# Down projection of a transformer block: pairs of output tiles as seven quarter products over the first eight contraction blocks

**Profile.** One profiled execution on the slowest core, in us unless ns is written; L12 is line 12 of the kernel. 1 busy time (PEld: TensorE's weight loads), 2 busy tenths in 40 slices (PEclk: granted clock), 3 DMA queues, 4 the chain that ended last, 5 costly groups with the idle time before them and its releaser, 6 DMA issues.

```text
span 1361.6 us, 24460 instructions
## 1 busy us (share of the span) xinstructions
PE 1344.5 (99%) x9730; PEld 1148.4 (84%) x9730; DVE 830.0 (61%) x1069; ACT 702.2 (52%) x1236; POOL 811.4 (60%) x601
## 2 busy tenths in 40 slices
PE   9999999999999999999999999999999999999998
PEld 6888787778889898988888887788888878999987
DVE  5135465466466887885545947344279857777732
ACT  4245566464357566665322578466473525445543
POOL 7643332563376876766655647854268846666782
PEclk9999999999999999999999999999999999999999
DMA  6332221221140223233333212200023222333322
GB/s 228 124 124 77 78 78 47 94 93 62 33 185 32 94 93 109 93 109 108 108 108 109 94 64 93 78 4 4 19 78 124 95 91 94 109 97 105 103 98 78
DMA packets 34517, 122.94 MB, mean 90 GB/s; under 512 B 3824, under 2 KB 4336, under 8 KB 34288
## 3 DMA queue, kind: packets, MB, share of 16 engines
q1 hardware_dynamic: 33696, 119.31, 25.8%
q10 hardware_dynamic: 720, 2.20, 0.5%
HBM read 119.40 MB, written 2.10 MB: 89 GB/s over the span
## 4 chain that ended last, share of the span: by engine, by line
PE 86%; DVE 4%; POOL 3%; issue 3%; ACT 2%; DMA 1%; SPq 0%; POOLq 0%; ACTq 0%; DVEq 0%
PE ps L627 13%; PE ps L628 13%; PE ps L629 13%; PE ps L1524 3%; PE ps L1526 3%; PE ps L1525 3%; POOL w_lo L2401 2%; PE ps L1035 2%; PE ps L1037 2%; PE ps L1036 2%; PE ps L1592 1%; PE ps L1593 1%; PE ps L1594 1%; PE ps L769 1%; PE ps L756 1%
## 5 line engine op out<-in xcount | busy, mean ns | idle before, releaser
L2401 POOL TENSOR_TENSOR w_lo<-stage,w_hi 128x512 fp32r<-128x512 f32 x346 | 511.1, 1502 | 329.8 <-ACT w_hi L1623 324.9
L1623 ACT ACTIVATE w_hi<-stage 128x512 fp32r<-128x512 f32 x312 | 178.8, 623 | 120.4 <-DMA stage<-w 105.2
L627 PE MATMUL ps<-x_hi,w_lo 128*128 128x512 f32 x536 | 213.2, 398 | 0.1
L628 PE MATMUL ps<-x_lo,w_hi 128*128 128x512 f32 x536 | 208.9, 390 | 0.0
L629 PE MATMUL ps<-x_hi,w_hi 128*128 128x512 f32 x536 | 208.8, 390 | 0.0
L627 PEld LDWEIGHTS ps<-x_hi,w_lo 128*128 128x128 f32 x536 | 100.7, 188 | 24.5 <-issue 2.6
L629 PEld LDWEIGHTS ps<-x_hi,w_hi 128*128 128x128 f32 x536 | 100.6, 188 | 21.2
L628 PEld LDWEIGHTS ps<-x_lo,w_hi 128*128 128x128 f32 x536 | 100.7, 188 | 20.7 <-issue 1.0
L2604 POOL TENSOR_TENSOR w_lo<-stage,w_hi 128x512 fp32r<-128x512 f32 x44 | 75.3, 1742 | 54.3 <-DVE s_val L3396 54.3
L2457 POOL TENSOR_TENSOR w_lo<-stage,w_hi 128x512 fp32r<-128x512 f32 x32 | 55.3, 1757 | 34.3 <-DVE us_val L3001 34.3
L2708 DVE TENSOR_TENSOR_SCAN ps<-ps,self_one 128x512 f32<-128x512 f32 (+1 forms) x64 | 49.1, 813 | 26.2 <-ACT ps L1685 26.2
(11 more groups left out here) (557 smaller groups left out, 3834.5 us busy)
## 6 DMA issues: line engine op xcount, KB each, us to landing
stage<-w SPq DMA_DIRECT2D x210, 512.0 KB, 3.5
extra_stage<-w SPq DMA_DIRECT2D x6, 512.0 KB, 6.4
H<-xT SPq DMA_DIRECT2D x3, 512.0 KB, 8.3
mem<-memT SPq DMA_DIRECT2D x2, 512.0 KB, 10.5
pool_n<-pool_count ACTq DMA_DIRECT2D x1, 1024.0 KB, 5.6
outT<-outs SPq DMA_DIRECT2D x4, 256.0 KB, 2.0
outT<-outs SPq DMA_DIRECT2D x2, 384.0 KB, 2.7
stage<-w SPq DMA_DIRECT2D x2, 256.0 KB, 3.5
```

The costliest lines, as they stand in the source:

```text
L627: pe.matmul(out, wl, hi(k), start=first, stop=False)
L628: pe.matmul(out, wh, lo(k), start=False, stop=False)
L1623: act.activation(unit_hi(b)[:, cols], unit_stage(b)[:, cols], ACT.Copy).then_inc(whi_made, 1)
L2401: pool.tensor_tensor(unit_lo(b)[:, cols], unit_stage(b)[:, cols], unit_hi(b)[:, cols].bitcast(F32), ALU.subtract).then_inc(wlo_made, 1)
```

**Timings so far.**

| what | value |
|---|---|
| median of three runs | 1363.48 us |
| the profiled execution's own time | 1363.32 us |
| its span in the trace | 1361.6 us |
| TensorE matmul busy | 1344.5 us (99%) |
| VectorE, ScalarE, GpSimd busy | 830.0 (61%), 702.2 (52%), 811.4 us (60%) |
| first and last matmul of down tiles 0 to 6 | 640.5 and 745.0 us |
| tile 7, in halves | 745.4 to 763.3 us |
| granted TensorE clock | 1.00 throughout these stretches |
| VectorE busy from 620.0 to 640.5 us | 9.63 of 20.50 us |
| VectorE busy in one down tile (654 to 669 us) | 7.15 of 15.00 us |

**Computes.**

```python
D_MODEL = 1024   # D_FF = 2816, 22 blocks of 128
def conv_ffn(h, w_up, conv_w, conv_b, w_down):
    u = h @ w_up
    ch = u.shape[-1]
    u = lax.conv_general_dilated(u, conv_w, window_strides=(1,), padding=((CONV_W - 1, 0),),
                                 dimension_numbers=('NWC', 'WIO', 'NWC'), feature_group_count=ch) + conv_b
    g, val = jnp.split(u, 2, axis=-1)
    return (jax.nn.gelu(g) * val) @ w_down
...
        h = layer_norm(DN_ALPHA * h + conv_ffn(h, ffn_up[layer], ffn_conv[layer], ffn_conv_b[layer], ffn_down[layer]),
                       ln_g[layer, 2], ln_b[layer, 2])
```

**Patch.** The first eight blocks of tiles 0 to 5 are computed in three pairs by the seven quarter products that the up projection uses; the other 14 blocks of each tile run first, plainly, in banks 0 to 3. The quarter products gather in banks 4 to 7. VectorE makes the sums of quarters of the finished activations (dt, four tiles of 128x1024), their low parts, the sums of weight quarters of each pair (ds), the addition of the shared product, and the addition of the quarter results to Y. The weight units of a pair are stored in another order: both tiles' second units, both third units, then both first units. Tile 6 stays whole, tile 7 stays in halves.

```diff
+        mean_g = at("mean_g", [P, 3, P], A0 + 96.5)
+        dt_hi = [at(f"dt_hi{n}", [P, QB, HS], 48 + 8 * n, F32R) for n in range(4)]
+        dt_lo = [at(f"dt_lo{n}", [P, QB, HS], 52 + 8 * n, F32R) for n in range(4)]
+        dt_val = [at(f"dt_val{n}", [P, QB, HS], kb) for n, kb in enumerate((24, 28, A0 + 88, A0 + 92))]
+        DS_AT = (24, 28, 101.5)
+        ds_hi = [at(f"ds_hi{n}", [P, UNIT // 2], kb, F32R) for n, kb in enumerate(DS_AT)]
+        ds_lo = [at(f"ds_lo{n}", [P, UNIT // 2], kb + 2, F32R) for n, kb in enumerate(DS_AT)]
+        ds_val = [at(f"ds_val{n}", [P, UNIT // 2], kb + 2) for n, kb in enumerate(DS_AT)]
+        down_e = at("down_e", [P, HS], 113.5)
...
-            def up_pair(p):
-
-                n, b = UP_SEVENTHS.index(p), U0["up"] + 2 * p
+            def seven_products(n, b, rows, t_his, t_los, s_his, s_los):
+
...
+            def up_pair(p):
+                pe.wait_ge(ff_conv, UP_BANKS + 2 * p - 2)
+                seven_products(UP_SEVENTHS.index(p), U0["up"] + 2 * p, (x_hi, x_lo), ut_hi, ut_lo, us_hi, us_lo)
...
-            pe.wait_ge(ff_conv, UP_BANKS + 2 * FFB - 3)
-            down_tile(0, U0["down"], 0, first=True)
-            pe.wait_ge(ff_conv, UP_BANKS + 2 * FFB)
-            pe.wait_ge(evac, EV0["down"] + CREDIT)
-            down_tile(1, U0["down"] + DOWN_UNITS, 1)
-            for t in range(2, KB - 1):
-                pe.wait_ge(y_made, t + (BEFORE["y_made"]["down"] + CREDIT - 1))
-                down_tile(t, U0["down"] + DOWN_UNITS * t, t % 2)
+            def down_rest(t, u, c, first=False):
+
+                o = 8 * (c - 1)
+                product(ps[:, down_bank(t), :], u, u % RING, lambda k: f_hi[:, 8 * c + k, :], lambda k: f_lo[:, 8 * c + k, :],
+                        (lambda k: (ff_made, 8 * c + k + 3)) if first else None,
+                        blocks=min(8, FFB - 8 * c), k0=o, last_k=FFB - 9)
+
+            def down_pair(p):
+
+                u = U0["down"] + 6 * p
+                if p == 0:
+                    pe.wait_ge(ff_conv, UP_BANKS + 2 * FFB - 3)
+                if p == 1:
+                    pe.wait_ge(ff_conv, UP_BANKS + 2 * FFB)
+                if p == 2:
+                    pe.wait_ge(y_made, BEFORE["y_made"]["down"] + CREDIT + 2)
+                down_rest(2 * p, u, 1, first=p == 0)
+                if p == 0:
+                    pe.wait_ge(ff_conv, UP_BANKS + 2 * FFB - 2)
+                    pe.wait_ge(evac, EV0["down"] + CREDIT)
+                down_rest(2 * p + 1, u + 1, 1)
+                down_rest(2 * p, u + 2, 2, first=p == 0)
+                down_rest(2 * p + 1, u + 3, 2)
+                if p:
+                    pe.wait_ge(y_made, BEFORE["y_made"]["down"] + CREDIT + 2 * p)
+                seven_products(SEVENTHS + p, u + 4, (f_hi, f_lo), dt_hi, dt_lo, ds_hi, ds_lo)
+
+            for p in range(DOWN_PAIRS):
+                down_pair(p)
+            pe.wait_ge(y_made, BEFORE["y_made"]["down"] + CREDIT + KB - 3)
+            down_tile(KB - 2, U0["down"] + DOWN_UNITS * (KB - 2), 0)
...
-            act.dma_start(levels[:], const[:, C0["levels"]:C0["scan"]].rearrange("p (l n) -> p l n", n=HB)).then_inc(levels_in_s, 16)
-            act.dma_start(scan_keep[:], const[:, C0["scan"]:CONST]).then_inc(levels_in_s, 16)
+            for n in range(4):
+                act.wait_ge(t_made_s, 4 + n + 1)
+                act.activation(dt_hi[n][:], dt_val[n][:], ACT.Copy).then_inc(t_hi_s, 1)
...
-            for k in range(KB - 1):
-                for c in range(DOWN_UNITS):
-                    if c == DOWN_UNITS - 1:
-                        down_square(k, slice(0, SEQ), k)
-                    split_hi(U0["down"] + DOWN_UNITS * k + c + AHEAD)
+            def down_sum_hi(p, n):
+                act.wait_ge(st_sum_s, 4 * (SEVENTHS + p) + (1, 3, 4)[n])
+                act.activation(ds_hi[n][:], ds_val[n][:], ACT.Copy).then_inc(st_hi_s, 1)
+
+            def down_copy(p, n):
+
+                to, of = ((UX1, UX0), (UY0, UX1), (UY1, UY0), (None, UE))[n]
+                act.wait_ge(st_done_s, 4 * (SEVENTHS + p) + (1, 3, 4, 2)[n])
+                act.activation(down_e[:] if n == 3 else quarter[:, to, :], quarter[:, of, :], ACT.Copy).then_inc(st_copy_s, 1)
+
+            def square_of_tile(k):
+                down_square(k, slice(0, SEQ), k)
+
+            for p in range(DOWN_PAIRS):
+                t, u = 2 * FFB + 6 * p, U0["down"] + 6 * p
+                if p:
+                    square_of_tile(2 * p - 2)
+                    split_hi(u + 2)
+                    square_of_tile(2 * p - 1)
+                split_hi(u + 3)
+                up_half_hi(t + 4, 0)
+                up_half_hi(t + 4, 1)
+                up_half_hi(t + 5, 1)
+                down_sum_hi(p, 0)
+                down_sum_hi(p, 1)
+                act.wait_ge(st_sum_s, 4 * (SEVENTHS + p) + 2)
+                up_half_hi(t + 5, 0)
+                down_sum_hi(p, 2)
+                split_hi(u + 6)
+                down_copy(p, 0)
+                down_copy(p, 1)
+                split_hi(u + 7)
+                down_copy(p, 2)
+                down_copy(p, 3)
+            u = U0["down"] + DOWN_UNITS * (KB - 2)
+            square_of_tile(KB - 4)
+            split_hi(u + 2)
+            square_of_tile(KB - 3)
+            split_hi(u + 3)
+            split_hi(u + 4)
+            act.dma_start(levels[:], const[:, C0["levels"]:C0["scan"]].rearrange("p (l n) -> p l n", n=HB)).then_inc(levels_in_s, 16)
+            act.dma_start(scan_keep[:], const[:, C0["scan"]:CONST]).then_inc(levels_in_s, 16)
+            square_of_tile(KB - 2)
+            split_hi(u + 5)
...
-            splits(U0["down"] + AHEAD, DOWN_UNITS * KB - AHEAD + 1)
+
+            def down_pair_lo(p):
+
+                b = U0["down"] + 6 * p + 4
+                for n, (d, part, after) in enumerate(((0, 0, 3), (0, 1, 4), (1, 1, 1), (1, 0, 2))):
+                    pool.wait_ge(st_sum_s, 4 * (SEVENTHS + p) + after)
+                    slot, cols = (b + d) % RING, slice(part * UNIT // 2, (part + 1) * UNIT // 2)
+                    pool.wait_ge(whi_made, 2 * b + n + 1)
+                    pool.tensor_tensor(w_lo[:, slot, cols], stage[:, slot, cols], w_hi[:, slot, cols].bitcast(F32),
+                                       ALU.subtract).then_inc(wlo_made, 1)
+
+            for p in range(DOWN_PAIRS):
+                if p:
+                    split_lo(U0["down"] + 6 * p + 2)
+                split_lo(U0["down"] + 6 * p + 3)
+                down_pair_lo(p)
+                split_lo(U0["down"] + 6 * p + 6)
+                split_lo(U0["down"] + 6 * p + 7)
+            for u in range(6 * DOWN_PAIRS + 2, DOWN_UNITS * KB + 1):
+                split_lo(U0["down"] + u)
...
+            def f_whole(n, r, c):
+                link(dve.tensor_tensor(dt_val[n][:], f_hi[:, QB * r:QB * r + QB, HALF[c]].bitcast(F32),
+                                       f_lo[:, QB * r:QB * r + QB, HALF[c]].bitcast(F32), ALU.add))
+
+            def down_t_first():
+                dve.wait_ge(unit_done, U0["up"] + 2 * UP_SEVENTHS[-1] + 2 + CREDIT)
+                dve.wait_ge(ff_made, KB + 2)
+                f_whole(3, 0, 0)
+                f_whole(2, 0, 1)
+
+            def down_t_second():
+                f_whole(1, 1, 1)
+
+            def down_t_third():
+                dve.tensor_tensor(dt_val[0][:], dt_val[2][:], dt_val[3][:], ALU.subtract).then_inc(t_made_s, 1)
+                dve.wait_ge(t_made_s, 4 + 1)
+                f_whole(3, 1, 0)
+
+            def down_t_last():
+                link(dve.tensor_tensor(dt_val[2][:], dt_val[1][:], dt_val[2][:], ALU.subtract))
+                dve.tensor_tensor(dt_val[1][:], dt_val[1][:], dt_val[0][:], ALU.subtract).then_inc(t_made_s, 2)
+                dve.wait_ge(t_made_s, 4 + 3)
+                dve.tensor_tensor(dt_val[3][:], dt_val[3][:], dt_val[1][:], ALU.subtract).then_inc(t_made_s, 1)
+                dve.wait_ge(t_made_s, 4 + 4)
+                for n in range(4):
+                    dve.wait_ge(t_hi_s, 4 + n + 1)
+                    dve.tensor_tensor(dt_lo[n][:], dt_val[n][:], dt_hi[n][:].bitcast(F32), ALU.subtract).then_inc(t_lo_s, 1)
+
+            def down_sums(p):
+
+                n, u = SEVENTHS + p, U0["down"] + 6 * p + 4
+                A11, A12, A21, A22 = (stage[:, (u + d) % RING, h * UNIT // 2:(h + 1) * UNIT // 2] for d in range(2) for h in range(2))
+                S1, S2, S4 = (ds_val[j][:] for j in range(3))
+                dve.wait_ge(whi_made, 2 * u + 3)
+                dve.tensor_tensor(S1, A21, A22, ALU.add).then_inc(st_sum_s, 1)
+                dve.wait_ge(st_sum_s, 4 * n + 1)
+                dve.tensor_tensor(A21, A11, A21, ALU.subtract).then_inc(st_sum_s, 1)
+                dve.tensor_tensor(S2, S1, A11, ALU.subtract).then_inc(st_sum_s, 1)
+                dve.wait_ge(st_sum_s, 4 * n + 3)
+                dve.tensor_tensor(S4, A12, S2, ALU.subtract).then_inc(st_sum_s, 1)
+                for j in range(3):
```

(119 more changed lines are left out.)

**Forecast.** The prediction took TensorE to bound the kernel in the down projection, with VectorE half idle. Its terms, -2.6 + 4.5 + 0.6 + 1.8 + 0.3 = +4.6 us, gave 1368.0 us, between 1363.0 and 1373.5.

**Outcome.** Run time went up by 1.0%.

The changed kernel takes 1378.57 us (median of five runs, 1377.35 to 1379.75) against 1363.48 us before: a ratio of 1.0105, 95% interval 1.0094 to 1.0117. It is 15.1 us slower. The prediction was 1368.0 us, at most 1373.5: the direction held, the size did not.

What follows compares the result with a forecast made beforehand.

Steps and rivals of the forecast that it cites:

- the direction: Whole kernel: slower by over 0.2%, chance 0.64; within 0.2%, 0.28; faster by over 0.2%, 0.08.
- new waits: Down projection: TensorE stalls of 4.5 us (first pair), 0.6 (pairs two and three), 1.8 (tile 6), 0.3 (tile 7).
- the gain: Pairs' first eight blocks: 10.1 us by quarters against 11.0 us plainly, so three pairs save about 2.6 us.
- the wait before tile 6: Tile 6 reuses bank 0, waiting for the last pair's Y after two additions of the shared product: 1.8 us.
- The first pair's wait: TensorE reaches quarter products at about 660 us, first low half comes at 661 to 667 us: 4.5 us stall.
- two conditions: First pair: uncontended VectorE work and smaller scaled mean matrices give about 1 us stall; tile 6 waits 1 us; time 1363 us.
- weights that come late: Pairs two and three: landing, high half, sums and low half exceed the 8.2 us available, losing 0.3 us each.
- The backlog at tile 7: Tile 7: a late VectorE may cost 0.3 us.

**Why the prediction was right in direction and too small.**

**The main cause of the measured 15.1 us is that TensorE, which ran without a gap before, stands still twice, for 6.1 us at the first pair's quarter products and for 5.0 us before tile 6, and works at half its clock after each wait, which costs another 1.3 and 2.9 us.** Together that is 15.3 us; the 1.6 us that the quarter products save and 1.5 us lost elsewhere nearly cancel. With tile 6 gathered in a bank that was free, its wait and its slow stretch went, 7.9 us in the trace, but only 4.2 us of the kernel's time, since 2.4 us returned at tile 7 and the first pair's slow stretch cost 1.2 us more in that run. With the first pair's weight sums made 4.3 us earlier the kernel took 6.1 us less; in its trace 5.4 us went at that pair, and another 1.4 us at tile 6, where the wait was as long but the low clock shorter. With the waits removed altogether, for which parts of VectorE's work were left out, it took 1364.06 us, the time of the kernel before.

The direction came out right for the reason that the forecast gave, new waits that outweigh the gain. The size failed in two steps: the forecast priced each wait at its own length and the lower clock behind it at nothing, where it cost 4.2 us, and it gave 1.8 us to the wait before tile 6, which took 5.0 us.

**The clock.** This step was missing, and it is the largest single miss. In the kernel before, one wait of 5.7 us put in at tile 6 cost 8.2 us, with the granted clock at 0.50 (1.2 GHz) until 3.6 us into the tile, which took 1.8 us longer; in the changed kernel the two falls cost 4.2 us. The Trainium skill, "TensorE: Matmul & The Clock Gate", section "What's actually happening", says that the throttled state is the default and that activity releases it. The trace agrees: the clock falls to 0.50 while TensorE stands still, 2.1 and 4.1 us into the two waits, and returns to 1.00 only after TensorE has worked again for 2.9 and 5.9 us.

**The wait before tile 6.** This is the term of the sum that was mis-sized most: 1.8 us forecast, 5.0 us measured. The forecast let VectorE stand ready when the third pair ended. It was not: the sums over quarters of the weights, their low parts and the adding of tile 3 into the norm's sums kept it busy without a gap from 722.1 us on, and it left tile 3 at 738.4 us, 2.1 us after TensorE had finished. The plain parts of tiles 4 and 5 came next, 1.4 us, and only then what the forecast counted, the two additions of the shared product and the addition to Y of tile 4, 1.5 us.

**The first pair's wait.** The forecast followed the right chain (last taps, sums and low parts of the activations, memsets, weight sums, first low half) and gave 4.5 us, within a start at 661 to 667 us; it came at 665.9 us and the wait was 6.1 us. The three sums and four low parts took 13.7 us where the forecast had 9 to 13: five of the seven ran at 2.2 us beside GpSimd, two at 1.2 us. The scaled mean matrices were cheaper (0.7 us, against 2.8 us in the kernel before, where GpSimd was busy beside them; here it was idle). Of the two conditions under which the forecast saw this wait shrink to 1 us, that the mean matrices get cheaper and that VectorE's work before the pair runs uncontended, only the first was met.

**The gain.** The forecast took off 2.6 us for 84 matmuls of 256 columns in place of 48 of 512 in each of three pairs, and charged 0.3 us each to pairs two and three for weights that come late, so 0.6 us was left to each of these. They took 29.45 and 29.53 us against 29.92 us for two plain tiles, a gain of 0.5 and 0.4 us. The matmuls themselves bring 0.7 us; 0.2 and 0.3 us goes at the change from plain to quarter products, of which a wait for the first low half is a part. With no wait left all three together brought 1.2 us. The forecast reckoned a plain matmul at 0.23 us, and the 0.227 us of the trace take off a part of its gain.

**The backlog at tile 7.** The forecast gave 0.3 us for a late VectorE at tile 7. In the changed kernel nothing was lost there (18.06 us, as before), because the wait before tile 6 gave VectorE the time; once that wait was removed, tile 7 took 2.4 us longer (20.4 against 18.1 us), and with the norm's sums of tiles 3 to 5 cut to 16 columns it took 18.1 us again. So the wait before tile 6 is partly VectorE's load in another place, and a free bank alone does not cure it.

**What stays open.** Behind the down projection the changed kernel loses another 1.3 us. In its trace the loss arises between 894 and 927 us, in the recurrence, whose program is the same. The kernel with no waits lost 1.8 us in the same part of the program. The kernel before with one wait put in lost 0.7 us behind the down projection, but at other places. The changed kernel's trace shows 1.0 us of waits of TensorE in that stretch that it puts down to no engine, and that the kernel before has not. What causes them was not tested.

**What to carry to other kernels.**

Before arithmetic is taken from an engine that never waits, add up what the new scheme asks of the engines that feed it, per stretch and at their contended durations: here 0.4 us a pair was bought with VectorE going from 54% busy to 80% between 640 and 763 us, and to 92% once the waits were shortened. A wait on the engine that bounds the kernel can cost more than its length, as waits of 5 to 6 us did here in every trace, since the granted clock falls with it, so first make the feeding work fit and give each result a bank that nothing late must release. When one wait is taken away, look where the same late engine is met next.

**What the runs showed of the hardware.**

- A long wait costs more than itself: one of 5.7 us in the kernel before cost 8.2 us, with tile 6 at 16.93 us in place of 15.10; after one of 5.0 us in the changed kernel the same tile took 18.0 us.
- The clock's fall is not a fixed function of the wait. The same wait of 5.0 us before tile 6 cost 2.9 us of slow work in the changed kernel and 1.5 us in the one with the first pair's weight sums made earlier: the clock fell 4.1 us into the wait and was back after 5.9 us of work in one, fell 4.5 us into it and was back after 2.9 us in the other. With the first pair's wait at about 2.0 us in three kernels the granted clock stayed at 1.00 in two of the profiled runs and fell to 0.50 in the third, 1.2 us after TensorE had resumed, for 3.4 us.
- VectorE's additions and subtractions with two inputs in SBUF took 0.69 us for 128x512 with GpSimd idle and mostly 1.7 to 1.8 us beside GpSimd's subtractions (1.2 and 2.2 us for 128x1024), in the kernel before and in the changed ones. The Trainium skill, "SBUF — State Buffer", section "SBUF: two separate sides", says that such a VectorE instruction and a GpSimd one exclude each other for their whole length; these rows agree.
